# Routing products of a token: two fp32r matmuls with two weight pieces in place of three bf16 matmuls with three

## The chip, the cores and the metric

The kernel runs on one core of one Trainium2 chip. The metric is device time in microseconds of one execution, the median of several runs. The kernel before took 1241.64 us (three runs, 1239.46 to 1242.24).

## The reference, cut to what matters

256 tokens of width 1024 go through two transformer blocks. The second ends in a product-key expert layer (PEER), and the change lies there. Each token has 8 heads, each head picks 16 of 16384 experts (numbered i1 * 128 + i2), so that a token has 128 picks, each with a weight g out of a softmax:

```python
experts = i1 * PEER_NKEYS + i2                 # (tokens, 8 heads, 16)
g = jax.nn.softmax(top_s.astype(jnp.float32), axis=-1)
act = jax.nn.gelu(jnp.einsum('cd,ced->ce', xc, expert_u[ec]))
return jnp.einsum('ce,ced->cd', gc * act, expert_v[ec])
```

## The kernel before, in words

The kernel gathers no experts. It computes all 16384 activations of every token densely and multiplies them by a dense matrix of routing weights, which is zero where a token didn't pick an expert. For one token that 128x128 matrix (i1 by i2) is a product of two matrices made from one-hots: hot1 has for each of the 128 picks (on the partitions) a one at its i1, wgt a g at its i2; hot1 transposed times wgt, over the picks, gives the sum of g at each (i1, i2). A one-hot is exact in any type, g is not, so it is cut into pieces whose products are summed in PSUM: three of 8 bits in bf16.

Matmuls elsewhere use fp32r, a 4-byte type with fewer mantissa bits that TensorE takes in one pass. There both sides are split in a high part and the rest (w_hi and w_lo, h_hi and h_lo), with three products: hi by hi, hi by lo, lo by hi. The trace shows fp32r operands of matmuls as f32.

The expert layer on TensorE (PE) runs in this order:

- Tiles 0 to 47 of the 128 u tiles (128 experts each, all 256 tokens, D = 1024 in 8 chunks), by `u_tile` and then `wide_tile`. Meanwhile VectorE finds the picks (top-16). After tile 43 six transposes bring the picks into the layout with picks on partitions: sel_1, sel_2 (i1, i2) and sel_w[0] (g), all in PSUM.
- Tiles 48 to 111, one `u_tile` each (24 matmuls of 256 columns) followed by one `quad` (line 1093 and on): the routing products of four tokens, one PSUM bank, 64 quads for 256 tokens. This is the stage of the change.
- Tiles 112 to 127 as wide tiles, then the 128 v tiles, the residual and the last norm.

In the stage the engines do this for quad q, each in the order of its own program:

- VectorE, `one_hots(q)`: waits until quad q - 2 is done (two buffers), makes hot2 (line 2287) and hot1 (line 2288) by comparing iota with the spread indices, then two weight pieces hot2 * sel_w[x] (line 2291), 128x512 each. Then `weigh_early(q - 1)`: waits for quad q - 1 and weighs the activations of the tiles before 48 (line 2299).
- ScalarE: `high_u` (two halves of w_hi of the next tile, line 1207), `gelu` of the tile before, `third_weights` (line 1508: hot2 times sel_w2, four activations 128x128), `copy_quad` of an earlier quad into a staging buffer (line 1527), which SP's queue writes to memory.
- POOL: two halves of w_lo per tile (line 1634) and every eighth tile the load of a modulation row, which VectorE reduces (line 1818).
- PE, `quad`: waits for hot1_ready, wgt_ready and wgt2_ready, and runs 4 tokens x 3 pieces of matmuls, hot1 stationary (128x128), a weight piece moving (128 columns). The helper `mm` is line 691; all matmuls but transposes have this line in the profile. Every matmul has its own weight load (PEld).

Before the first quad VectorE cuts g into the three pieces, seven operations in a row (lines 2265 to 2276), from the PSUM tile sel_w[0] into sel_w[0], sel_w[1] (PSUM) and sel_w2 (SBUF).

Of the kernel before, what the change touches and what calls it, by code (L numbers as in the profile page):

```python
# [26 lines left out]
F32 = mybir.dt.float32  # L27
F32R = mybir.dt.float32r
BF16 = mybir.dt.bfloat16
U32 = mybir.dt.uint32  # L30
ALU = mybir.AluOpType
ACT = mybir.ActivationFunctionType
AX = mybir.AxisListType.X

P = 128
T = 256
# [15 lines left out]
GBANKS = (2, 3, 6, 7)  # L52
# [97 lines left out]
POOL_TILES = 48  # L150
# [8 lines left out]
COPY_LAG = 4  # L159
# [22 lines left out]
def block_program(nc, x_t, p_t, params, consts, weights, c_rows, mods, w2k, w2v, pe, keys, u_t, v_rows, final_rows,  # L182
                  bias_one, c_dram, bias_dram, g_dram, out_t):
    with ExitStack() as ctx:
        def sb(name, shape, dt=F32):
            return ctx.enter_context(nc.sbuf_tensor(name, shape, dt))

        def sem(name):
            return ctx.enter_context(nc.semaphore(name))

        psum = ctx.enter_context(nc.psum_tensor("psum", [P, 8, 512], F32))
        arena = sb("arena", [P, P, T])
        ring = sb("ring", [P, RING, D])
        xres = sb("xres", [P, KC, T])
# [1 line left out]
        w_lo = sb("w_lo", [P, 4, HSLOT], F32R)  # L196
        h_parts = sb("h_parts", [P, KC, 2, T], F32R)
        h_hi, h_lo = h_parts[:, :, 0, :], h_parts[:, :, 1, :]
        s_sb = sb("s_sb", [P, TT * 2 * HEADS * NKEYS])
        par = sb("par", [P, NPAR])  # L200
        ident = sb("ident", [P, P])
# [23 lines left out]
        def flat(a, n):  # L225
            return arena[:, a:a + n, :].rearrange("p a b -> p (a b)")
# [56 lines left out]

        ring_keys = flat(120, 4).rearrange("p (h k) -> p h k", h=HEADS)

        def quad_pair(region):
            return region.bitcast(BF16).rearrange("p (b t k) -> p b t k", b=2, t=4)

        hot1, hot2 = quad_pair(flat(112, 2)), quad_pair(flat(114, 2))
        wgt = [quad_pair(r) for r in (flat(116, 2), flat(118, 2), s_sb[:, 2304:2816])]  # L290
        sel_1, sel_2 = psum[:, 4, 0:T], psum[:, 4, T:2 * T]
        sel_w = [psum[:, 5, T * x:T * x + T] for x in range(2)]
        sel_w2, high_part, rest = (s_sb[:, T * x:T * x + T] for x in (0, 2, 3))
        piece = s_sb[:, T:T + T // 2].bitcast(BF16)


        def late_of(bank):
# [119 lines left out]
        sel_read = sem("sel_read")  # L417
        hot1_ready = sem("hot1_ready")
        wgt_ready = sem("wgt_ready")
        hot2_ready = sem("hot2_ready")  # L420
        wgt2_ready = sem("wgt2_ready")
        early_weighted = sem("early_weighted")
        route_done = sem("route_done")
        g_read = sem("g_read")
# [24 lines left out]
        for s in STEPS:  # L449
            k = s[0]  # L450
# [79 lines left out]
        for k in range(NSPLIT):  # L530
            s, i = SLOTS[SLOT_OF_SPLIT[k]]
# [4 lines left out]
            last = i == SLOTS_OF.get(s[-1], 1) - 1 or s[0] != "proj"  # L536
# [135 lines left out]
        def _(pe_):  # L672
# [17 lines left out]
            def mm(out, lhs, rhs, start, stop, **kw):  # L690
                return nc.tensor.matmul(out, lhs, rhs, start=start, stop=stop, **kw)  # L691
# [95 lines left out]
            for s in STEPS:  # L787
# [8 lines left out]
                elif kind == "norm":  # L796
                    k = s[1]
# [9 lines left out]
                    if k == 2:  # L807
                        for c in range(KC):
                            last = mm(psum[:, 7, 0:T], ones[:, :], blk(SQ + c), c == 0, c == KC - 1)
                        last.then_inc(x1_ssq, 1)  # L810
                elif kind == "proj" and s[1] in ROWS:
                    jobs, width, cols = ROWS[s[1]]
                    k0, slots = SPLIT[SLOT_AT[s]], SLOTS_OF.get(s[1], 1)
                    take, at, done = (take_v, VT, v_done) if jobs == 4 else (take_a, AT, a_done)
# [3 lines left out]
                    for x in range(2 * slots):  # L818
                        half = half_ready(k0 + x // 2, x % 2)
                        for j in range(jobs):  # L820
# [5 lines left out]
                            i, col = (j // 2, (j % 2) * T) if jobs == 4 else (j, 0)  # L826
                            for y in range(each):
                                c = x * each + y
                                t = slice(P * i, P * i + P)
# [4 lines left out]
                                last = mm(o, h_hi[:, c, t], w_lo[:, half, w], False, end)  # L834
# [14 lines left out]
                elif kind == "gates":  # L849
# [3 lines left out]
                    for i in range(TT):  # L853
                        last = nc.tensor.transpose(out[:, P * i:P * i + P], blk(GT)[:, P * i:P * i + P], ident[:, :])
                    last.then_inc(a_done, 1)
                elif kind == "scores":
                    p = s[1]
                    while pending:
                        rope_turn(pending.pop(0))
                    if p < 8:  # L860
# [3 lines left out]
                        b = p % 4  # L864
                        q, k = blk(base + b), blk(base + 4 + b)
                    else:
# [3 lines left out]
                        q, k = blk(NQ + (p - 8) // 2), blk(KS if p % 2 == 0 else KW)  # L870
# [3 lines left out]
                    for m in range(2):  # L874
                        r = slice(DH * m, DH * m + DH)
                        mm(out[:, m, 0:P], q[r, 0:P], k[r, 0:P], True, True)
                        last = mm(out[:, m, P:TRI], q[r, P:T], k[r, :], True, True)
                    last.then_inc(scores_done, 1)
                elif kind == "turn":
                    p = s[1]  # L880
# [7 lines left out]
                    for m in range(1 if p < 4 else 2):  # L888
                        for c in range(3):
                            last = nc.tensor.transpose(turned[:, m, c * P:c * P + P],  # L890
                                                       ex_of(p)[:, m, c * P:c * P + P], ident[:, :])
                    last.then_inc(turn_done, 1)
                elif kind == "pv":
                    p = s[1]
# [6 lines left out]
                    if p < 4:  # L901
                        v = flat(DV, 4).rearrange("p (i n) -> p i n", i=TT)
                        mm(out, v[:, 0, P * p:P * p + P], pt[:, 0, 0:T], True, False)
                        last = mm(out[:, P:T], v[:, 1, P * p:P * p + P], pt[:, 0, T:TRI], False, True)
                    elif p < 8:
                        v = flat(MV, 4).rearrange("p (i n) -> p i n", i=TT)
                        for i in range(TT):
                            for m in range(2):
                                o, at = out[DH * m:DH * m + DH, P * i:T], P * (p - 4) + DH * m
                                last = mm(o, v[:, i, at:at + DH], pt[:, m, T * i:T + P * i], i == 0, i == 1)  # L910
                    else:
                        pe_.wait_ge(a_read, filled("proj", "nv", TT - 1))
                        v = flat(NV, 2).rearrange("p (i n) -> p i n", i=TT)
                        for m in range(2):
                            mm(out[DH * m:DH * m + DH, :], bd[:, m, (p - 8) // 2, :], cpt[:, m, :], True, False)
                        for w, pp in ((0, pt_of(p - 1)), (1, pt)):
                            for i in range(TT):
                                for m in range(2):
                                    o, at = out[DH * m:DH * m + DH, P * i:T], P * w + DH * m
                                    last = mm(o, v[:, i, at:at + DH], pp[:, m, T * i:T + P * i], False, w == 1 and i == 1)  # L920
# [11 lines left out]
                elif kind == "merge":  # L932
                    pe_.wait_ge(max_done, 32)
                    for nb in range(KC):
                        k = SPLIT[SLOT_AT[s]] + nb
                        for ab in range(2):
# [3 lines left out]
                            for c4 in range(4):  # L940
                                c = 4 * ab + c4
                                part_ready(kind)(c)
                                last = split_mms(out, half, c4 * P, (h_hi[:, c, :], h_lo[:, c, :]), c4 == 0, c4 == 3)
# [22 lines left out]
                elif kind in ("cmpk1", "cmpv1"):  # L966
                    s = (kind[:4],)
# [3 lines left out]
                    if which == 0:  # L971
                        for g in range(2):
                            last = mm(out[DH * g:DH * g + DH, 0:CMP_PAD], w2s[0], h1[0][:, g, :], True, True)
# [6 lines left out]
                elif kind == "cmps":  # L980
# [5 lines left out]
                    for i in range(TT):  # L986
                        for r in range(4):
                            for g in range(2):
                                at = (i * 4 + r) * CMP_PAD
# [92 lines left out]
            for k in range(3):  # L1082
                for i in range(TT):
                    at = ((k % 2) * TT + i) * P
# [5 lines left out]
            def quad(s, q, first):  # L1090
                pe_.wait_ge(hot1_ready, q + 1)
                pe_.wait_ge(wgt_ready, q + 1)
                pe_.wait_ge(wgt2_ready, q + 1)
                if not first:
                    pe_.wait_ge(g_read, q - 3)
                elif s < 2:
                    pe_.wait_ge(u_summed, POOL_TILES - 1 + s - WIDE_FROM)
                for j in range(4):
                    for x in range(3):
                        last = mm(psum[:, GBANKS[s], j * P:j * P + P], hot1[:, s % 2, j, :], wgt[x][:, s % 2, j, :], x == 0, x == 2)  # L1100
                last.then_inc(route_done, 1)

            for s in range(4):
# [81 lines left out]
        def _(act):  # L1185
# [313 lines left out]
            act.wait_ge(topk_step, SOFT_STEP)  # L1499
            nc.scalar.activation(blk(106), blk(106), ACT.Exp).then_inc(soft_exp, 1)  # L1500
            wide_loop(SOFT_TILE, POOL_TILES, WIDE_EARLY, WIDE_FROM)
            act.wait_ge(sel_read, 6)

            def third_weights(s, q):
                act.wait_ge(hot2_ready, q + 1)
                for t in range(4):
                    col = sel_w2[:, 4 * q + t:4 * q + t + 1] if isinstance(q, int) else sel_w2[:, bass.ds(q * 4 + t, 1)]
                    last = nc.scalar.activation(wgt[2][:, s % 2, t, :], hot2[:, s % 2, t, :], ACT.Copy, scale=col)  # L1508
                last.then_inc(wgt2_ready, 1)

            for s in range(COPY_LAG):
                high_u(s, POOL_TILES + s, False)
                if s < 2:
                    copy_wide(WIDE_EARLY[s + 2], POOL_TILES - 2 + s)
                for n in ((4, 3), (2,), (1,), ())[s]:
                    gelu_wide(POOL_TILES - n, POOL_TILES - n + 1 - WIDE_FROM)
                if s >= 2:
                    gelu(s + 2, POOL_TILES + s - 2)
                third_weights(s, s)

            def copy_quad(s, q, more):

# [7 lines left out]
            for s in range(4):  # L1530
                high_u(s, first + s, False)
                gelu(s + 2, first + s - 2)
                third_weights(s, COPY_LAG + s)
                copy_quad(s, s, None)
            with act.Fori(first // 4 + 1, (POOL_TILES + QUADS) // 4) as it:
                for s in range(4):
                    high_u(s, it * 4 + s, False)
                    gelu(s + 2, it * 4 + s - 2)
                    third_weights(s, it * 4 + s - POOL_TILES)
                    copy_quad(s, it * 4 + s - first, it - first // 4)  # L1540
            for s in range(COPY_LAG):
                n = POOL_TILES + QUADS + s
# [247 lines left out]
        def _(dve):  # L1790
# [471 lines left out]
            last.then_inc(topk_step, 1)  # L2262
            sum_next(SEL_TILE)
            dve.wait_ge(sel_done, 1)
            v.tensor_copy(piece, sel_w[0]).then_inc(sel_read, 1)
            dve.wait_ge(sel_read, 1)
            v.tensor_copy(high_part, piece).then_inc(sel_read, 1)
            dve.wait_ge(sel_read, 2)
            v.tensor_tensor(rest, sel_w[0], high_part, ALU.subtract).then_inc(sel_read, 1)
            dve.wait_ge(sel_read, 3)  # L2270
            v.tensor_copy(sel_w[0], high_part)
            v.tensor_copy(piece, rest).then_inc(sel_read, 1)
            dve.wait_ge(sel_read, 4)
            v.tensor_copy(sel_w[1], piece).then_inc(sel_read, 1)
            dve.wait_ge(sel_read, 5)
            v.tensor_tensor(sel_w2, rest, sel_w[1], ALU.subtract).then_inc(sel_read, 1)
            dve.wait_ge(sel_read, 6)

            def spread(row, q):
                return bc(row[:, 4 * q:4 * q + 4].unsqueeze(2), [P, 4, P])  # L2280
# [280 lines left out]
```

## Time and profile before

| | us |
|---|---|
| median of the runs | 1241.64 |
| the profiled execution's own time | 1240.11 |
| its span in the trace | 1238.3 |
| PE busy | 1194.8 (96%) |
| VectorE busy | 910.8 (74%) |
| ScalarE busy | 782.8 (63%) |
| POOL busy | 567.5 (46%) |

The span runs from the first instruction to the last. PE's busy time is that of its matmuls, PEld's that of the weight loads beside them. The granted clock is a share of 2.4 GHz. A row of the chain of waits is followed back from the last instruction, always to what released it. Starts and lengths in a timeline are in us, and the list of instructions by group has its means in ns. Matmuls are pipelined: the recorded length of one (0.22 to 0.40 us) is longer than the distance to the next, so their pace is read from starts.

### The profile page before, as it was taken

The page shows a single profiled execution, that of the slowest core. Times are in us where ns is not written, and L with a number is a line of the kernel's source. Part 1 is how long each engine was busy: PE and PEld are TensorE (multiplying, and loading weights), DVE is VectorE, ACT ScalarE, POOL GpSimd, SP SyncE. Part 2 cuts the span into 40 slices and gives each one's busy share as a digit, 9 for nine tenths or more (in the row PEclk, how much of TensorE's full clock was granted, in tenths as well). Part 3 has the DMA queues.
Part 4 walks back from the last instruction along what each step waited for, and adds up shares of the span by engine and source line. Part 5 has one row for each costly group of instructions (what it writes and reads, how often), then busy time and mean ns, then how long its engine had stood idle before and what let it go on. Part 6 is the DMA issues. An engine that isn't in the chain of part 4 may idle for free.

```text
span 1238.3 us, 26848 instructions
## 1 busy us (share of the span) xinstructions
PE 1194.8 (96%) x8352; PEld 1078.4 (87%) x8352; DVE 910.8 (74%) x1889; ACT 782.8 (63%) x1784; POOL 567.5 (46%) x505
## 2 busy tenths in 40 slices
PE   8999999988897999999999999999999999999997
PEld 8989988988887999888999999998888888888885
DVE  5776768889575839997788888861676767686776
ACT  5446676465765555667887788876655555555554
POOL 3664543435464348998877777779200000000000
PEclk9999999999989999999999999999999999999999
DMA  6668656538633445555666666667676676767663
GB/s 238 225 205 297 231 195 199 171 119 300 245 128 120 135 123 173 185 187 184 197 213 210 198 202 215 201 209 274 198 247 203 192 259 191 256 196 259 192 197 103
DMA packets 85829, 249.88 MB, mean 202 GB/s; under 512 B 8019, under 2 KB 29692, under 8 KB 84988
## 3 DMA queue, kind: packets, MB, share of 16 engines
q1 hardware_dynamic: 77356, 209.62, 53.3%
q0 software_dynamic: 8400, 39.34, 8.6%
q8 instruction: 38, 0.62, 0.2%
q14 instruction: 35, 0.29, 0.1%
HBM read 237.38 MB, written 13.12 MB: 202 GB/s over the span
## 4 chain that ended last, share of the span: by engine, by line
PE 86%; DVE 7%; ACT 3%; issue 3%; DMA 1%; POOL 1%; DVEq 0%; ACTq 0%; SPq 0%; POOLq 0%
PE psum L691 85%; DVE w_lo L1804 1%; DVE s_sb L1818 1%; ACT w_hi L1207 1%; DMA ring<-v_rows 1%; DVE arena L1857 1%; PE psum L890 0%; DVE rstd L1798 0%; ACT arena L1366 0%; ACT arena L1190 0%; DVE arena L2013 0%; DVE xres L1938 0%; POOL arena L1717 0%; DVE arena L1919 0%; ACT L1366 0%
## 5 line engine op out<-in xcount | busy, mean ns | idle before, releaser
L691 PE MATMUL psum<-h_parts,w_hi 128*128 128x256 f32 (+1 forms) x3216 | 678.6, 304 | 20.7 <-DVE w_lo L1804 7.2
L1634 POOL TENSOR_TENSOR w_lo<-ring,w_hi 128x512 fp32r<-128x512 f32 x368 | 492.3, 1349 | 273.5 <-ACT w_hi L1207 264.8
L1207 ACT ACTIVATE w_hi<-ring 128x512 fp32r<-128x512 f32 x734 | 445.1, 627 | 255.9 <-PE psum L691 245.6
L691 PEld LDWEIGHTS psum<-h_parts,w_hi 128*128 128x128 f32 x3216 | 517.4, 192 | 56.7 <-issue 21.9
L691 PE MATMUL psum<-h_parts,w_lo 128*128 128x256 f32 x1832 | 518.3, 283 | 0.0
L691 PEld LDWEIGHTS psum<-h_parts,w_lo 128*128 128x128 f32 x1832 | 351.2, 192 | 0.0
L691 PE MATMUL psum<-w_hi,h_parts 128*128 128x512 f32 (+1 forms) x1184 | 346.3, 376 | 3.9 <-DVE w_lo L1804 1.9
L691 PEld LDWEIGHTS psum<-w_hi,h_parts 128*128 128x128 f32 x1184 | 216.7, 188 | 47.1 <-issue 6.7
L1804 DVE TENSOR_TENSOR w_lo<-ring,w_hi 128x512 fp32r<-128x512 f32 x238 | 188.5, 793 | 83.7 <-ACT w_hi L1207 83.0
L691 PE MATMUL psum<-w_lo,h_parts 128*128 128x512 f32 (+1 forms) x592 | 221.8, 375 | 0.0
L2331 DVE TENSOR_TENSOR w_lo<-ring,w_hi 128x512 fp32r<-128x512 f32 x128 | 88.5, 691 | 61.4 <-ACT w_hi L1207 57.7
L691 PEld LDWEIGHTS psum<-w_lo,h_parts 128*128 128x128 f32 x592 | 111.4, 188 | 20.0
L1757 POOL DMA_DIRECT2D s_sb<-routing_weights x5 | 2.7, 545 | 243.7 <-DVE arena L2317 243.7
L1508 ACT ACTIVATE s_sb<-arena,s_sb 128x128 bf16<-128x128 bf16 x256 | 81.8, 392 | 46.9 <-DVE arena L2287 46.9
L691 PE MATMUL psum<-arena 128*128 128x128 bf16 (+7 forms) x916 | 96.9, 268 | 3.2 <-ACT s_sb L1457 1.5
L1190 ACT ACTIVATE arena<-psum 128x256 f32<-128x256 f32 x98 | 36.6, 378 | 98.3 <-PE psum L691 95.1
L2291 DVE TENSOR_TENSOR arena<-arena,psum 128x512 bf16<-128x512 bf16 x128 | 81.6, 677 | 0.0
L691 PEld LDWEIGHTS psum<-arena 128*128 128x128 bf16 (+4 forms) x916 | 66.8, 131 | 13.1 <-issue 3.7
L1818 DVE CUSTOM_DVE_ANT_0 s_sb<-arena,s_sb,par 128x1024 f32<-128x1024 f32 x40 | 70.8, 1770 | 0.0
L2145 DVE TENSOR_TENSOR arena<-psum,arena 128x256 f32<-128x256 f32 x56 | 23.4, 419 | 47.7 <-ACT arena L1469 47.4
L2299 DVE TENSOR_TENSOR arena<-psum,arena 128x192 f32<-128x192 f32 x64 | 22.8, 356 | 46.5 <-PE psum L691 43.2
L2323 DVE TENSOR_TENSOR h_parts<-arena,h_parts 128x256 fp32r<-128x256 f32 x128 | 53.6, 419 | 0.0
(214 smaller groups left out, 1000.0 us busy)
## 6 DMA issues: line engine op xcount, KB each, us to landing
ring<-u_t SPq DMA_DIRECT2D x128, 512.0 KB, 3.7
ring<-v_rows SPq DMA_DIRECT2D x128, 512.0 KB, 3.7
ring<-weights SPq DMA_DIRECT2D x115, 512.0 KB, 4.2
arena<-mods POOLq DMA_DIRECT2D x48, 512.0 KB, 5.7
routing_weights<-s_sb SPq DMA_DIRECT2D x32, 320.0 KB, 4.2
s_sb<-routing_weights POOLq DMA_DIRECT2D x5, 2048.0 KB, 9.8
bias_rows<-bias_row POOLq DMA_DIRECT2D x1, 1536.0 KB, 12.7
xres<-x_t SPq DMA_DIRECT2D x2, 512.0 KB, 4.6
```

What stands on the lines that cost most here:

```text
L691: return nc.tensor.matmul(out, lhs, rhs, start=start, stop=stop, **kw)
L1190: nc.scalar.activation(dst, src, func, **kw).then_inc(a_read, 1)
L1207: nc.scalar.activation(w_hi[:, half, :], src, ACT.Copy).then_inc(hi_done, 1)
L1508: last = nc.scalar.activation(wgt[2][:, s % 2, t, :], hot2[:, s % 2, t, :], ACT.Copy, scale=col)
L1634: nc.gpsimd.tensor_tensor(w_lo[:, half, :], src, w_hi[:, half, :].bitcast(F32), ALU.subtract)\
L1804: v.tensor_tensor(w_lo[:, half, :], src, w_hi[:, half, :].bitcast(F32), ALU.subtract)\
L1818: v.tensor_tensor_reduce(spare, src, c, 1.0, pcol("b_mod", m), ALU.mult, ALU.add, mod[:, m:m + 1])\
L2145: v.tensor_tensor(arena[:, n, :], psum[:, bank, T:2 * T], arena[:, n, :], ALU.add).then_inc(u_summed, 1)
L2291: last = v.tensor_tensor(wgt[x][:, q % 2, :, :], hot2[:, q % 2, :, :], spread(sel_w[x], q), ALU.mult)
L2299: v.tensor_tensor(a, early_of(psum[:, GBANKS[q % 4], :]), a, ALU.mult).then_inc(early_weighted, 1)
L2323: v.tensor_tensor(h_lo[:, s % 4, :], arena[:, n, :], h_hi[:, s % 4, :].bitcast(F32), ALU.subtract)\
L2331: v.tensor_tensor(w_lo[:, half, :], ring[:, (NSLOT + P + s) % RING, HSLOT:D], w_hi[:, half, :].bitcast(F32), ALU.subtract).then_inc(lo1_do ...
```

## The change

Each product of a token is made of two matmuls in fp32r, with two pieces of 12 bits. hot1 and both weight tiles become fp32r (4 bytes), hot2 stays bf16. The buffers move to fit: hot1 takes blocks 112 to 115 of the arena, wgt_0 blocks 116 to 119, wgt_1 the start of s_sb, hot2 the place in s_sb where the third piece was. ScalarE's `third_weights`, its semaphore and PE's wait for it are gone. The cut into pieces has four VectorE operations where it had seven.

```diff
-        hot1, hot2 = quad_pair(flat(112, 2)), quad_pair(flat(114, 2))
-        wgt = [quad_pair(r) for r in (flat(116, 2), flat(118, 2), s_sb[:, 2304:2816])]
+        hot2 = s_sb[:, 2304:2816].bitcast(BF16).rearrange("p (b t k) -> p b t k", b=2, t=4)
+        hot1, wgt_0, wgt_1 = (nc.alloc_sbuf_tensor_at(name, [P, 2, 4, P], F32R, offset=at) for name, at in
+                              (("hot1", arena_at + 112 * T * 4), ("wgt_0", arena_at + 116 * T * 4), ("wgt_1", s_at)))
+        wgt = wgt_0, wgt_1
+        high_part = nc.alloc_sbuf_tensor_at("high_part", [P, T], F32R, offset=s_at + 2816 * 4)[:, :]
+        rest = s_sb[:, 2816 + T:2816 + 2 * T]
...
             def quad(s, q, first):
                 pe_.wait_ge(hot1_ready, q + 1)
                 pe_.wait_ge(wgt_ready, q + 1)
-                pe_.wait_ge(wgt2_ready, q + 1)
...
                 for j in range(4):
-                    for x in range(3):
-                        last = mm(psum[:, GBANKS[s], j * P:j * P + P], hot1[:, s % 2, j, :], wgt[x][:, s % 2, j, :], x == 0, x == 2)
+                    for x in range(2):
+                        last = mm(psum[:, GBANKS[s], j * P:j * P + P], hot1[:, s % 2, j, :], wgt[x][:, s % 2, j, :], x == 0, x == 1)
...
-            act.wait_ge(sel_read, 6)
-
-            def third_weights(s, q):
-                act.wait_ge(hot2_ready, q + 1)
-                for t in range(4):
-                    col = sel_w2[:, 4 * q + t:4 * q + t + 1] if isinstance(q, int) else sel_w2[:, bass.ds(q * 4 + t, 1)]
-                    last = nc.scalar.activation(wgt[2][:, s % 2, t, :], hot2[:, s % 2, t, :], ACT.Copy, scale=col)
-                last.then_inc(wgt2_ready, 1)
...
-            v.tensor_copy(piece, sel_w[0]).then_inc(sel_read, 1)
+            v.tensor_copy(high_part, sel_w[0]).then_inc(sel_read, 1)
             dve.wait_ge(sel_read, 1)
-            v.tensor_copy(high_part, piece).then_inc(sel_read, 1)
+            v.tensor_tensor(rest, sel_w[0], high_part.bitcast(F32), ALU.subtract).then_inc(sel_read, 1)
             dve.wait_ge(sel_read, 2)
-            v.tensor_tensor(rest, sel_w[0], high_part, ALU.subtract).then_inc(sel_read, 1)
+            v.tensor_copy(sel_w[0], high_part.bitcast(F32))
+            v.tensor_copy(sel_w[1], rest).then_inc(sel_read, 1)
             dve.wait_ge(sel_read, 3)
-            v.tensor_copy(sel_w[0], high_part)
-            v.tensor_copy(piece, rest).then_inc(sel_read, 1)
-            dve.wait_ge(sel_read, 4)
-            v.tensor_copy(sel_w[1], piece).then_inc(sel_read, 1)
-            dve.wait_ge(sel_read, 5)
-            v.tensor_tensor(sel_w2, rest, sel_w[1], ALU.subtract).then_inc(sel_read, 1)
-            dve.wait_ge(sel_read, 6)
```

The three calls of `third_weights` in ScalarE's program go with it.

## Rows read from the trace of the kernel before

**Rows 1.** The page: busy us, share, instructions; the chain; one costly group.

```profile
PE 1194.8 (96%) x8352; PEld 1078.4 (87%) x8352; DVE 910.8 (74%) x1889; ACT 782.8 (63%) x1784; POOL 567.5 (46%) x505
...
PE psum L691 85%; DVE w_lo L1804 1%; DVE s_sb L1818 1%; ACT w_hi L1207 1%; DMA ring<-v_rows 1%; DVE arena L1857 1%; PE psum L890 0%; DVE rstd L1798 0%; ACT arena L1366 0%; ACT arena L1190 0%; DVE arena L2013 0%; DVE xres L1938 0%; POOL arena L1717 0%; DVE arena L1919 0%; ACT L1366 0%
...
L1804 DVE TENSOR_TENSOR w_lo<-ring,w_hi 128x512 fp32r<-128x512 f32 x238 | 188.5, 793 | 83.7 <-ACT w_hi L1207 83.0
```

**Rows 2.** 603 to 831 us: busy PE, PEld, DVE, ACT, POOL, clock, DMA, GB/s.

```profile
603.00:831.00 228.00, 228.00 (x2277) 225.29 (x2276) 183.26 (x327) 180.80 (x501) 171.71 (x134) 1.00 0.67 206
```

**Rows 3.** Waits from 603 to 831 us: total us, times, longest.

```profile
POOL w_lo L1634 <- ACT w_hi L1207: 56.3, 62, 1.8
ACT s_sb L1508 <- DVE arena L2287: 46.9, 48, 2.4
DVE arena L2299 <- PE psum L691: 40.7, 48, 0.9
```

**Rows 4.** PE's timeline (start, length, in us): first and last quad begin.

```profile
602.97 0.29 PE L691 MATMUL psum<-arena 128*128 128x128 bf16 x2
...
830.61 0.29 PE L691 MATMUL psum<-arena 128*128 128x128 bf16 x2
```

**Rows 5.** PE's timeline around one quad.

```profile
700.53 0.29 PE L691 MATMUL psum<-arena 128*128 128x128 bf16 x2
...
701.15 0.22 PE L691 MATMUL psum<-s_sb,arena 128*128 128x128 bf16 x1
701.18 0.48 PE L691 MATMUL psum<-h_parts,w_hi 128*128 128x256 f32 x2
701.50 0.28 PE L691 MATMUL psum<-h_parts,w_lo 128*128 128x256 f32 x1
701.62 0.40 PE L691 MATMUL psum<-h_parts,w_hi 128*128 128x256 f32 x2
701.86 0.28 PE L691 MATMUL psum<-h_parts,w_lo 128*128 128x256 f32 x1
```

**Rows 6.** Timeline of the weight loads at the end of that quad.

```profile
701.15 0.30 PEld L691 LDWEIGHTS psum<-h_parts,w_hi 128*128 128x128 f32 x2
```

**Rows 7.** PE's timeline in a wide tile, and at a plain fp32 matmul.

```profile
834.87 0.40 PE L691 MATMUL psum<-h_parts,w_hi 128*128 128x512 f32 x1
835.11 0.28 PE L691 MATMUL psum<-h_parts,w_lo 128*128 128x256 f32 x1
...
977.59 1.88 PE L691 MATMUL psum<-arena,ones 128*128 128x512 f32 x4
```

**Rows 8.** PE's timeline at the six transposes after tile 43.

```profile
587.31 0.81 PE L1085 MATMUL psum<-ident,arena 128*128 128x128 f32 x6
```

**Rows 9.** Groups by line and shape, 603 to 831 us: busy us, mean ns.

```profile
L691 PEld LDWEIGHTS psum<-h_parts,w_hi 128*128 128x128 f32 x1008 | 156.6, 192 | 0.0
L1508 ACT ACTIVATE s_sb<-arena,s_sb 128x128 bf16<-128x128 bf16 x248 | 79.3, 392 | 46.9 <-DVE arena L2287 46.9
L2291 DVE TENSOR_TENSOR arena<-arena,psum 128x512 bf16<-128x512 bf16 x124 | 79.0, 677 | 0.0
L691 PEld LDWEIGHTS psum<-arena 128*128 128x128 bf16 x510 | 36.7, 98 | 2.8
L2299 DVE TENSOR_TENSOR arena<-psum,arena 128x192 f32<-128x192 f32 x63 | 22.4, 356 | 44.0 <-PE psum L691 40.7 <-ACT arena L1474 2.5
L1818 DVE CUSTOM_DVE_ANT_0 s_sb<-arena,par 128x1024 f32<-128x1024 f32 x8 | 14.1, 1760 | 0.0
```

**Rows 10.** Groups of VectorE by line and shape, from 590 us on.

```profile
L2331 DVE TENSOR_TENSOR w_lo<-ring,w_hi 128x512 fp32r<-128x512 f32 x128 | 88.5, 691 | 61.4 <-ACT w_hi L1207 57.7
L2317 DVE TENSOR_TENSOR arena<-arena,s_sb 128x512 f32 x24 | 25.3, 1052 | 0.0
```

**Rows 11.** VectorE's timeline: last operation of the cut, weights of quad 0.

```profile
594.36 0.42 DVE L2276 TENSOR_TENSOR s_sb<-s_sb,psum 128x256 f32<-128x256 f32 x1
...
596.01 1.27 DVE L2291 TENSOR_TENSOR arena<-arena,psum 128x512 bf16<-128x512 bf16 x2
```

More of the change, by code:

```diff
@@ L191, in block_program @@
         psum = ctx.enter_context(nc.psum_tensor("psum", [P, 8, 512], F32))
+        arena_at = -(-nc.sbuf_base // 32) * 32
         arena = sb("arena", [P, P, T])
@@ L198, in block_program @@
         h_hi, h_lo = h_parts[:, :, 0, :], h_parts[:, :, 1, :]
+        s_at = -(-nc.sbuf_base // 32) * 32
         s_sb = sb("s_sb", [P, TT * 2 * HEADS * NKEYS])
@@ L284, in block_program @@
         ring_keys = flat(120, 4).rearrange("p (h k) -> p h k", h=HEADS)
-        def quad_pair(region):
-            return region.bitcast(BF16).rearrange("p (b t k) -> p b t k", b=2, t=4)
-        hot1, hot2 = quad_pair(flat(112, 2)), quad_pair(flat(114, 2))
-        wgt = [quad_pair(r) for r in (flat(116, 2), flat(118, 2), s_sb[:, 2304:2816])]
+        hot2 = s_sb[:, 2304:2816].bitcast(BF16).rearrange("p (b t k) -> p b t k", b=2, t=4)
[4 more added lines that the diff above has]
+        rest = s_sb[:, 2816 + T:2816 + 2 * T]
         sel_1, sel_2 = psum[:, 4, 0:T], psum[:, 4, T:2 * T]
         sel_w = [psum[:, 5, T * x:T * x + T] for x in range(2)]
-        sel_w2, high_part, rest = (s_sb[:, T * x:T * x + T] for x in (0, 2, 3))
-        piece = s_sb[:, T:T + T // 2].bitcast(BF16)
         def late_of(bank):
@@ L420, in block_program @@
         hot2_ready = sem("hot2_ready")
-        wgt2_ready = sem("wgt2_ready")
         early_weighted = sem("early_weighted")
@@ L1518, in _ @@
                     gelu(s + 2, POOL_TILES + s - 2)
-                third_weights(s, s)
             def copy_quad(s, q, more):
@@ L1532, in _ @@
                 gelu(s + 2, first + s - 2)
-                third_weights(s, COPY_LAG + s)
                 copy_quad(s, s, None)
@@ L1538, in _ @@
                     gelu(s + 2, it * 4 + s - 2)
-                    third_weights(s, it * 4 + s - POOL_TILES)
                     copy_quad(s, it * 4 + s - first, it - first // 4)
```

## The prediction

> **What bounds the kernel now.** I read the page first. TensorE is busy for 96% of the span and carries the chain of waits, 85% of the span at the one line that issues matmuls (L691); VectorE is at 74%, ScalarE at 63% [rows 1]. The changed instructions sit in one stage, the 64 steps in which PE runs an expert tile (24 fp32r matmuls of 256 columns) and then a quad (routing products of four tokens). So I read that stage alone: the busy times between 603 and 831 us, then who waits for whom there. PE is busy for all 228.00 us at a granted clock of 1.00, the 2.4 GHz level [rows 2]. In the list of waits PE doesn't appear at all: POOL waits 56.3 us for ScalarE's w_hi, ScalarE 46.9 us for VectorE's one-hots, VectorE 40.7 us for PE [rows 3]. The others run at PE's pace, and nothing that they do is on the path.
>
> The first quad starts at 602.97 us, the last at 830.61 us; between are 63 periods, so a period is 227.64 / 63 = 3.613 us [rows 4]. It splits as follows. Inside the expert tile one matmul starts at 701.50, two in the row of 701.62, the next at 701.86: three in 0.36 us, 0.12 us each, and 24 of them make 2.88 us [rows 5]. The quad's first matmul starts at 700.53, its twelfth at 701.15: 0.62 us for eleven steps of 0.056 us [rows 5]. From that twelfth start to the next expert tile is the remaining 3.613 - 2.88 - 0.62 = 0.11 us. The rows show what this 0.11 is: the fp32r weight load begins at 701.15 with the last bf16 matmul [rows 6]; the matmul behind it is recorded as lasting too long (0.48 for the pair where the next pair has 0.40), and counting back from 701.50 in steps of 0.12 puts its real start at 701.26 [rows 5]. So an fp32r load of 128 columns needs about 0.11 us before its matmul may go, and it can't begin before the previous matmul has taken the array. Behind a matmul of 256 columns (0.12 us) that is hidden; behind one of 128 columns it isn't.
>
> **The change, part by part.** *PE, the quads.* Twelve bf16 products of 128 columns become eight fp32r products of 128 columns, in 64 quads. The trace has no fp32r product with fewer than 256 columns, so its pace needs bounds. From above: 0.12 us, the pace with 256 columns [rows 5]. From below: half of that, 0.06 us, if the pace were columns alone; 512 columns take 0.24 us (834.87 to 835.11) and 256 take 0.11 to 0.12, which looks like time by columns [rows 7]. Between them lie the nearest rows by shape: transposes with a 128x128 fp32 stationary side and 128 columns. Six of them lie within 0.81 us, and one alone lasts between 0.22 us (a bf16 product) and 0.28 us (one of 256 columns), so their starts are 0.106 to 0.118 us apart [rows 8, 5]. The exposed load gave the same number in another way. I take 0.11 us: the eight products are bound by their weight loads, not by their columns.
>
> The quad from first to last start is then 7 x 0.11 = 0.77 us in place of 0.62. The step out of it into the expert tile stays 0.11 us (the same load, just as exposed), the step into it stays 0.12. Per period +0.15 us (0.147 with the unrounded 0.623), times 64: +9.4 us. With 0.107 it would be 7 x 0.107 - 0.623 = 0.126, +8.1 us; with 0.12 it is +13.9 us. So fewer products cost more: four fewer per quad, but each waits for a load twice as long as the step of the products that go. The loads' own rows say so: 98 ns for bf16 against 192 ns for fp32 tiles [rows 9].
>
> The Trainium skill has this rule in "TensorE: Matmul & The Clock Gate", section "Weight-path perf modes": the fast weight load applies to 128 weights when the type isn't FP32, and section "LDWEIGHTS" puts a plain load at P/1.2 ns, 106.7 for 128 columns. The exposed load of 0.11 us agrees. By that figure alone the sum would be an estimate of 7 x 0.1067 - 0.623 = 0.124 us per period, +7.9 us.
>
> *ScalarE* loses the third weights: 4 x 64 activations of 0.392 us or so, 79.3 us in the stage, and its wait of 46.9 us for the one-hots [rows 9, 3]. It had 180.8 busy of 228 us [rows 2], and PE never waited for it; this is worth 0. *PE's semaphore wait* for the third weights goes: 0, since it never ended late.
>
> *VectorE* keeps four operations of 128x512 per quad. Their outputs (hot1, both weights) are 4 bytes wide rather than 2. The two with bf16 inputs take 677 ns now [rows 9]. fp32r outputs of 128x512 elsewhere take 691 ns, in a stretch, and 793 ns as the mean of one line over the run [rows 10, 1]. Per period VectorE has 4 x 0.677 + 0.356 + 8 modulations x 1.76 / 64 = 3.28 us [rows 9]; with 0.691 it has 3.34, under 3.76, so it stays hidden: 0. With 0.793 it would be 3.75, just level. The wait order also holds: the one-hots of quad q+1 are made while PE is in the expert tile ahead of quad q, a whole period ahead, so VectorE may be 3 us late before PE notices.
>
> *The split of the weights* before the first quad falls from seven VectorE operations, the last at 594.36 us and 0.42 long, to four [rows 11]: one or two us earlier. But the first quad starts at 602.97 [rows 4], nearly six us after VectorE's weights of quad 0 are done (596.01 + 1.27) [rows 11]. Hidden: 0. No DMA, queue or ring changes; loads of u tiles follow PE's slower pace.
>
> **Sum.** Against the profiled execution (1240.11 us, span 1238.3): 1240.11 + 9.4 = 1249.5. That execution lies 1.5 us below the median of the three runs (1241.64), from which the sum is 1251.0. I take 1250.
>
> **Rivals.** (a) *The products are bound by columns (faster).* Place: the quad; the mechanism is that the fp32r load hides in full behind 128 columns. Pace 0.06: 8 x 0.06 = 0.48 against 0.62 + 0.11 = 0.73 us, -0.25 x 64 = -16 us: 1225 (-13 if the step out stays at 0.11). It decides for the faster side once the pace is under about 0.62 / 7 = 0.089 us. For it: time by columns at 256 and 512. Against it: the exposed 0.11 and the transposes. 8%. The Trainium skill, same page, section "Back-to-back issue gap", gives N/2.4 + 2.5 ns for any type; by it the estimate would be 8 x 55.8 ns per quad, about -18 us. The bf16 quads follow it (0.056), the 0.24 us of 512 fp32r columns does not quite.
>
> (b) *Short fp32r products lose the one-pass rate.* Nothing in the trace shows one under 256 columns, and plain fp32 matmuls are slow here: one of 512 columns shows as four records over 1.88 us [rows 7]. If each product took four bf16 steps, 4 x 0.056 = 0.223 us, the quad has 8 x 0.223 = 1.79 for 0.73: +1.06 x 64 = +67 us: 1308. As four full passes with a load each (4 x 0.11 x 8 = 3.52 us for 0.73) it would be +178 us. Against it: at 256 columns fp32r shows as one record and 0.12 us. 8%, nearly all at the first price.
>
> (c) *VectorE becomes the bound.* With fp32r outputs beyond 0.80 us each its period passes PE's. The dearest 128x512 rows of VectorE take 1.05 us [rows 10]: 4 x 1.05 + 0.356 + 0.22 = 4.78 us, +1.17 x 64 = +75 us; at 0.82 it would be 3.86, +16 us. The 691 ns rows speak against it. 4%.
>
> (d) *The load hides half*, a pace of 0.089 us, so that it comes out even: 2%.
>
> **Numbers.** The forecast has 78%, and its own spread (0.107 to 0.12 per product, and 1 to 2 us between executions) is 1247 to 1257; I widen to 1245 to 1262 for a step into or out of the quad that costs a little more. Outside that lie (a), most of (b) and the dear end of (c). Within 0.2% (2.5 us) is what can't be told from no change. Faster 0.08 (a), same 0.02 (d), slower 0.90 (the forecast, b and c).
>
> **What would show it.** Period of the quads 3.75 to 3.77 us in place of 3.613, constant over all 64; matmuls of the quad 0.11 us apart, recorded as fp32; PE still without a wait in the stage and at clock 1.00; ScalarE's busy time down by about 80 us with no gain; VectorE's operations within 0.70 us. I am wrong if the quad's matmuls stand 0.06 us apart (a) or over 0.2 (b), if PE shows waits for VectorE (c), or if the granted clock in the stage falls.

## The result

The changed kernel takes 1250.95 us (median of four runs, 1248.19 to 1251.05) against 1241.09 us before (1239.46 to 1242.24): ratio 1.0076, 95% interval 1.0064 to 1.0087, so 8 to 11 us slower. The forecast was 1250. The medians differ by 9.9 us. The profiled execution took 1251.05 us with a span of 1249.1 us, against 1240.11 and 1238.3.

The page of the changed kernel, busy us, share and count by engine, answers to [rows 1]:

```profile
PE 1205.3 (96%) x8096; PEld 1092.3 (87%) x8096; DVE 911.0 (73%) x1886; ACT 717.7 (57%) x1528; POOL 562.7 (45%) x505
```

256 matmuls fewer and 10.5 us more of TensorE's time; ScalarE has 65 us less to do, and the kernel is none the faster for it. The stage, with the busy columns of [rows 2], is full of TensorE's work as before, at the same granted clock, and in the list of waits (603 to 840 us, against [rows 3]) TensorE doesn't appear. ScalarE has traded its third weights for waiting on TensorE (119.8 us):

```profile
603.00:831.00 228.00, 228.00 (x1936) 228.00 (x1935) 177.35 (x314) 112.39 (x241) 161.59 (x130) 1.00 0.65 201
```

```profile
ACT w_hi L1206 <- PE psum L691: 119.8, 126, 1.4
POOL w_lo L1621 <- ACT w_hi L1206: 66.7, 108, 1.1
DVE arena L2280 <- PE psum L691: 49.8, 54, 1.0
DVE arena L2280 <- ACT arena L1473: 2.7, 1, 2.7
```

TensorE's timeline (start, length) shows where the time went. The first quad and the last against [rows 4], and one quad with what stands around it against [rows 5]:

```profile
604.09 1.01 PE L691 MATMUL psum<-wgt,hot 128*128 128x128 f32 x8
...
841.81 0.67 PE L691 MATMUL psum<-wgt,hot 128*128 128x128 f32 x5
```

```profile
702.08 0.28 PE L691 MATMUL psum<-h_parts,w_lo 128*128 128x256 f32 x1
702.20 1.01 PE L691 MATMUL psum<-wgt,hot 128*128 128x128 f32 x8
703.05 0.45 PE L691 MATMUL psum<-h_parts,w_hi 128*128 128x256 f32 x2
703.33 0.28 PE L691 MATMUL psum<-h_parts,w_lo 128*128 128x256 f32 x1
```

(The row at 841.81 is cut by the edge of the stretch that was asked for; its start counts.) The period is (841.81 - 604.09) / 63 = 3.773 us, where it was 3.613: +0.160 us, times 64 = +10.2 us. A quad with its step out takes 3.773 - 2.88 = 0.893 us in place of 0.73, or 0.112 us per product. The weight loads' timeline shows them in one row without a gap. This is the row of the changed kernel that answers to [rows 6]. A load's record is 0.192 us long, so the starts of the eight lie within 0.98 - 0.19 = 0.79 us, 0.11 apart: like those of matmuls, the records are longer than the steps, so the step, and not the record, is taken as the time that a load costs.

```profile
702.08 0.98 PEld L691 LDWEIGHTS psum<-wgt,hot 128*128 128x128 f32 x8
702.99 0.30 PEld L691 LDWEIGHTS psum<-h_parts,w_hi 128*128 128x128 f32 x2
```

The groups of the stage (603 to 843 us; busy us and mean ns) show the other terms, against [rows 9]: fp32r outputs cost VectorE nothing (677 to 679 ns).

```profile
L2272 DVE TENSOR_TENSOR wgt<-s_sb,psum 128x512 fp32r<-128x512 bf16 x124 | 79.1, 678 | 0.0
L691 PEld LDWEIGHTS psum<-wgt,hot 128*128 128x128 f32 x512 | 62.8, 192 | 0.0
L2269 DVE TENSOR_TENSOR hot<-iota,psum 128x512 fp32r<-128x512 f32 x62 | 42.1, 679 | 0.0
L2268 DVE TENSOR_TENSOR s_sb<-iota,psum 128x512 bf16<-128x512 f32 x62 | 42.0, 677 | 0.0
```

The spans differ by 10.8 us, of which the stage explains 10.2. The first quad starts 1.1 us later, and the part behind the stage is 0.5 us shorter. The 1.1 us is there before any changed instruction runs: the six transposes of [rows 8] start at 587.31 us before and at 588.53 after, 1.2 us later.

```profile
588.53 0.82 PE L1085 MATMUL psum<-ident,arena 128*128 128x128 f32 x6
```

### The profile page after: what moved, and what is told of

Same layout as the page of the kernel before. It is cut to its first block, busy times and chain, and to the rows that moved or that the text cites. A ratio compares the mean times of both kernels' runs of the same rounds, so it can differ in the third digit from the quotient of the medians.

```text
span 1249.1 us, 25809 instructions
## 1 busy us (share of the span) xinstructions
PE 1205.3 (96%) x8096; PEld 1092.3 (87%) x8096; DVE 911.0 (73%) x1886; ACT 717.7 (57%) x1528; POOL 562.7 (45%) x505
## 4 chain that ended last, share of the span: by engine, by line
PE 83%; DVE 7%; issue 3%; ACT 3%; POOL 3%; POOLq 0%; DVEq 0%; ACTq 0%
PE psum L691 83%; POOL w_lo L1621 2%; DVE s_sb L1805 1%; ACT w_hi L1206 1%; DVE w_lo L1791 1%; DVE arena L1844 1%; PE psum L890 0%; DVE rstd L1785 0%; ACT arena L1365 0%; ACT arena L1189 0%; DVE arena L2000 0%; DVE xres L1925 0%; POOL arena L1704 0%; DVE arena L1906 0%; ACT L1365 0%
## 5 line engine op out<-in xcount | busy, mean ns | idle before, releaser
L1206 ACT ACTIVATE w_hi<-ring 128x512 fp32r<-128x512 f32 x734 | 453.0, 630 | 377.6 <-PE psum L691 369.1
L1621 POOL TENSOR_TENSOR w_lo<-ring,w_hi 128x512 fp32r<-128x512 f32 x368 | 487.4, 1329 | 289.9 <-ACT w_hi L1206 278.9
L1791 DVE TENSOR_TENSOR w_lo<-ring,w_hi 128x512 fp32r<-128x512 f32 x238 | 188.5, 793 | 81.8 <-ACT w_hi L1206 81.1
L2272 DVE TENSOR_TENSOR wgt<-s_sb,psum 128x512 fp32r<-128x512 bf16 x128 | 81.6, 678 | 0.0
L691 PE MATMUL psum<-wgt,hot 128*128 128x128 f32 x512 | 64.6, 269 | 0.0
L691 PEld LDWEIGHTS psum<-wgt,hot 128*128 128x128 f32 x512 | 62.8, 192 | 0.0
L1561 ACT ACTIVATE h_parts<-arena 128x256 fp32r (+1 forms) x128 | 51.5, 402 | 0.1
```

What stands on the lines that cost most here:

```text
L1206: nc.scalar.activation(w_hi[:, half, :], src, ACT.Copy).then_inc(hi_done, 1)
L1561: nc.scalar.activation(h_hi[:, s, :], arena[:, n, :], ACT.Copy).then_inc(act_hi, 1)
L1621: nc.gpsimd.tensor_tensor(w_lo[:, half, :], src, w_hi[:, half, :].bitcast(F32), ALU.subtract)\
L1791: v.tensor_tensor(w_lo[:, half, :], src, w_hi[:, half, :].bitcast(F32), ALU.subtract)\
L2272: last = v.tensor_tensor(wgt[x][:, q % 2, :, :], hot2[:, q % 2, :, :], spread(sel_w[x], q), ALU.mult)
```

## The experiments

Each changes the quads alone. The theory to be tested is that a matmul with a stationary side of 128 fp32r columns can't follow the one before it by less than 0.112 us, the time of its load. The rivals are the cost of columns, a fixed price of each short fp32r matmul whatever its load, and something outside TensorE. In a timeline like rows are joined and carry the form of the first, and a row at the edge of the stretch that was asked for is cut; only its start counts.

**e1: ScalarE's part alone.** The kernel before without the third weights on ScalarE, TensorE's twelve products kept.

```diff
-                pe_.wait_ge(wgt2_ready, q + 1)
...
-    last = mm(..., hot1[:, s % 2, j, :], wgt[x][:, s % 2, j, :], x == 0, x == 2)
+    last = mm(..., hot1[:, s % 2, j, :], wgt[x % 2][:, s % 2, j, :], x == 0, x == 2)
...
-                third_weights(s, s)          # and the other two calls
```

> The kernel before with ScalarE's third weights left out: the second piece stands in for the third in the matmuls, so TensorE keeps its twelve bf16 products per quad (the routing weights come out wrong by the third piece). My theory (only the pace of TensorE counts in the stage, and nobody else is waited for): no change, period of the quads 3.613 us, 1241 us, ScalarE's busy time down by about 80 us. Rival (the change has a gain on ScalarE's side, hidden under its loss on TensorE): faster by more than 2.5 us, period under 3.613.

Measured: 1241.68 us, ratio to before 0.9999 (0.9989 to 1.0009). TensorE's timeline, first and last quad:

```profile
604.52 0.84 PE L691 MATMUL psum<-arena 128*128 128x128 bf16 x12
...
832.16 0.45 PE L691 MATMUL psum<-arena 128*128 128x128 bf16 x5
```

The period is 227.64 / 63 = 3.613 us, to the last digit that of before. ScalarE's busy time falls from 782.8 to 716.7 us, by 66 us where about 80 were expected. This work is worth nothing in the stage, and no gain hides in the change's result.

```profile
PE 1193.7 (96%) x8352; PEld 1076.2 (87%) x8352; DVE 912.9 (74%) x1889; ACT 716.7 (58%) x1528; POOL 562.5 (45%) x505
```

**e2: the number of products alone.** The kernel before with two bf16 pieces, eight products.

```diff
-                    for x in range(3):
-                        last = mm(..., x == 0, x == 2)
+                    for x in range(2):
+                        last = mm(..., x == 0, x == 1)
...
-                third_weights(s, s)          # and the other two calls
```

> The kernel before with the third bf16 piece left out everywhere (routing weights keep 16 bits): eight bf16 products per quad, the same number as after the change, in the 2-byte type. My theory (a bf16 product costs 0.056 us, an fp32r one 0.112): 4 x 0.056 = 0.22 us less per period than before, period 3.39 us, -14.3 us: 1227 us, 24 us under the changed kernel. Rival (a quad of eight products costs what it does after the change, whatever the type, by waits around it): period 3.77, about 1251 us.

Measured: 1225.83 us, ratio 0.9871 (0.9855 to 0.9888).

```profile
603.53 0.62 PE L691 MATMUL psum<-arena 128*128 128x128 bf16 x8
...
816.47 0.51 PE L691 MATMUL psum<-arena 128*128 128x128 bf16 x6
```

212.94 / 63 = 3.380 us: eight bf16 products cost 0.23 us less per period than twelve, and 0.393 us less than the eight fp32r products of the changed kernel. So going from three pieces to two is worth about -15 us, and the 4-byte type took +25 us in return. That is the change's result in two halves.

**e5: half the loads, the same columns.** The changed kernel with the products of two tokens in one matmul of 256 columns.

```diff
-                for j in range(4):
+                for j in (0, 2):
                     for x in range(2):
-                        last = mm(psum[:, GBANKS[s], j * P:j * P + P], hot1[:, s % 2, j, :], wgt[x][:, s % 2, j, :], ...)
+                        last = mm(psum[:, GBANKS[s], j * P:(j + 2) * P], hot1[:, s % 2, j, :],
+                                  wgt[x][:, s % 2, j:j + 2, :].rearrange("p t k -> p (t k)"), ...)
```

> The changed kernel with its fp32r routing products taken in pairs of tokens: four matmuls of 256 columns in place of eight of 128, the same columns in all and half the weight loads (both tokens of a pair get the one-hot of the first, so the routing weights are wrong). Theory of the loads: a load of 0.112 us is hidden behind 256 columns, a product costs 0.12, the step out of the quad too: period 28 x 0.12 = 3.36 us, -0.41 x 64 = -26 us against the changed kernel, about 1225 us. Rival (fp32r columns stream at half rate when a matmul has 128 of them, or by 4-byte reads): the columns cost the same, period between 3.6 and 3.77, 1240 to 1251 us.

Measured: 1224.66 us, ratio 0.9861 (0.9845 to 0.9878).

```profile
604.37 0.64 PE L691 MATMUL psum<-wgt,hot 128*128 128x256 f32 x4
...
816.05 0.64 PE L691 MATMUL psum<-wgt,hot 128*128 128x256 f32 x4
```

211.68 / 63 = 3.360 us, 28 x 0.12 exactly. The same 1024 fp32r columns per quad take 0.48 us with four loads and 0.89 with eight. Time by columns at a fixed rate is out. A slow rate of columns in matmuls of 128 alone would fit this run too, and so would a fixed price per short matmul; e3 and e4 bear on these.

**e3: half the columns in four products, the same loads.** The changed kernel with the second piece's products cut to 64 moving columns.

```diff
-                        last = mm(psum[:, GBANKS[s], j * P:j * P + P], hot1[:, s % 2, j, :], wgt[x][:, s % 2, j, :], ...)
+                        n = DH if x else P                # DH is 64
+                        last = mm(psum[:, GBANKS[s], j * P:j * P + n], hot1[:, s % 2, j, :], wgt[x][:, s % 2, j, 0:n], ...)
```

> The changed kernel with the second piece's products cut to 64 of their 128 moving columns, the weight loads as they are (half of the low piece is left out). Theory of the loads (each product of 128 or fewer columns waits 0.112 us for its load of 128 stationary columns): nothing changes, period 3.77 us, 1251 us. Rival (the time is by moving columns, 128 of them at 0.112 us): four products of a quad cost 0.056 less each, period 3.55 us, -14 us, 1237 us.

Measured: 1250.56 us, ratio to before 1.0080 (1.0064 to 1.0097), where the changed kernel has 1.0076.

```profile
604.06 0.98 PE L691 MATMUL psum<-wgt,hot 128*128 128x128 f32 x8
...
841.36 0.98 PE L691 MATMUL psum<-wgt,hot 128*128 128x128 f32 x8
```

237.30 / 63 = 3.767 us, 0.006 under the changed kernel: a quarter of the moving columns is gone, and nothing with it. The list of groups has the 256 products with 64 moving columns, which the rows above join with the others:

```profile
L691 PE MATMUL psum<-wgt,hot 128*128 128x64 f32 x256 | 58.7, 246 | 0.0
```

This speaks against a slow rate of columns, but not yet against a fixed price per matmul.

**e4: half the load in four products, the same moving columns.** The second piece's products with 64 stationary columns.

```diff
-                        last = mm(psum[:, GBANKS[s], j * P:j * P + P], hot1[:, s % 2, j, :], wgt[x][:, s % 2, j, :], ...)
+                        n = DH if x else P
+                        last = mm(psum[0:n, GBANKS[s], j * P:j * P + P], hot1[:, s % 2, j, 0:n], wgt[x][:, s % 2, j, :], True, True)
```

> The changed kernel with the second piece's products cut to 64 of their 128 stationary columns, all 128 moving columns kept (the low piece overwrites the high one in half of the rows, so the routing weights are wrong). Theory of the loads: a load of 64 columns takes half, 0.056 us, about the 0.06 that the moving columns need, so four products of a quad cost 0.05 less each: period 3.57 us, -13 us, about 1238 us. Rival (time by moving columns): nothing changes, period 3.77 us, 1251 us.

Measured: 1237.76 us, ratio to before 0.9970 (0.9957 to 0.9982).

```profile
604.39 0.80 PE L691 MATMUL psum<-wgt,hot 128*128 128x128 f32 x8
...
828.25 0.46 PE L691 MATMUL psum<-wgt,hot 128*128 128x128 f32 x4
```

223.86 / 63 = 3.553 us, 0.220 below the changed kernel: 0.055 us less for each of four products with half the stationary columns. The records of the loads shrink with them, from 190 to 138 ns, where e3 left them at 192:

```profile
L691 PEld LDWEIGHTS psum<-wgt,hot 128*128 128x128 f32 x256 | 45.7, 190 | 0.0
L691 PEld LDWEIGHTS psum<-wgt,hot 128*64 128x64 f32 x256 | 35.3, 138 | 0.0
```

Against e3, this says which side sets the pace of a product with 128 stationary columns: the stationary one. A fixed price per matmul would have left the time as it was, so it is out as well, by this run alone. A product with 64 stationary columns is left with 0.112 - 0.055 = 0.057 us, the pace of a bf16 product of 128 moving columns. So its load takes 0.057 us at most; either side may set that pace. The edit also makes each of the four products start a new sum and write 64 rows of PSUM, which no run tests by itself.

**e6: two pieces in a 2-byte type.** An fp16 piece holds 11 bits, so two hold 22, near the 24 that the change has by its two pieces of 12; no run here measures how many bits are kept. The weights (0 to 1) are scaled by 4096 ahead of the cut, to keep the low piece away from fp16's smallest numbers, and back where VectorE and ScalarE read the product. The diff is against the kernel before, main lines only.

```diff
+F16 = mybir.dt.float16
+G_SCALE = 4096.0
...
-        def quad_pair(region):
-            return region.bitcast(BF16).rearrange(...)
+        def quad_pair(region, dt=F16):
+            return region.bitcast(dt).rearrange(...)
-        hot1, hot2 = quad_pair(flat(112, 2)), quad_pair(flat(114, 2))
+        hot1, hot2 = quad_pair(flat(112, 2)), quad_pair(flat(114, 2), BF16)
...
+            v.tensor_scalar(sel_w2, sel_w[0], G_SCALE, None, ALU.mult).then_inc(sel_read, 1)
...
-                v.tensor_tensor(a, early_of(...), a, ALU.mult)
+                v.scalar_tensor_tensor(a, early_of(...), 1.0 / G_SCALE, a, ALU.mult, ALU.mult)
...
-                nc.scalar.activation(dst, late_of(...), ACT.Copy)
+                nc.scalar.activation(dst, late_of(...), ACT.Copy, scale=1.0 / G_SCALE)
```

The products are eight as in e2, and the third weights are gone.

> Two pieces as in the change, but in fp16 (11 bits each, 22 together, the weights scaled by 4096 ahead of the cut and back where the product is read): eight fp16 products per quad, hot1 in fp16, hot2 in bf16, no third weights. My theory (the load is dear for 4-byte types alone): a product costs 0.056 us as in bf16, period 3.39 us, -14 us against before: 1227 us, and 24 us under the changed kernel, ratio to before 0.9885. Rival (only bf16 has the short load): 0.112 per product, period 3.77 us, 1251 us.

Measured: 1226.43 us, ratio 0.9876 (0.9859 to 0.9892).

```profile
604.29 0.62 PE L693 MATMUL psum<-arena 128*128 128x128 f16 x8
...
817.23 0.62 PE L693 MATMUL psum<-arena 128*128 128x128 f16 x8
```

212.94 / 63 = 3.380 us, the period of bf16. Its groups by line (603 to 818 us) show the loads at the 98 ns of bf16 where fp32r has 192, and the scaling for nothing: 353 ns for the operation that [rows 9] has at 356.

```profile
L2287 DVE SCALAR_TENSOR_TENSOR arena<-psum,arena 128x192 f32<-128x192 f32 x64 | 22.6, 353 | 27.6 <-PE psum L693 25.5 <-ACT arena L1475 2.1
L693 PEld LDWEIGHTS psum<-arena 128*128 128x128 f16 x512 | 28.8, 98 | 2.8
```

This is a version that beats both kernels: 15 us (1.1 to 1.4%) under the one before, 24.5 us under the changed one, with pieces of 22 bits together. e2 has the same period with pieces of 16 bits together.

## Why the prediction was right

| step | predicted | measured |
|---|---|---|
| only TensorE's pace counts in the stage | no wait of TensorE | none; e1's time is 0.9999 of that before |
| pace of an fp32r product of 128 columns | 0.11 us, bounds 0.06 and 0.12 | 0.112 |
| step out of the quad | stays 0.11 | not measured alone; with the eight products 0.893 us in place of 0.88 |
| period of the quads | 3.75 to 3.77 us | 3.773 |
| the stage | +9.4 us | +10.2 |
| VectorE's fp32r outputs | 0.68 to 0.69 us, hidden | 0.678, 0.679 |
| cut of the weights | hidden | hidden: quad 0's weights are done at 596.35 us, the quad starts at 604.09 |
| ScalarE's busy time | about -80 us, worth 0 | -65, worth 0 |

The number that carried it was the exposed load: a step of 0.11 us between a product of 128 columns and a matmul behind it, found in the kernel before, where one such step stood in every period [rows 5, 6]. The change makes eight of them. Eight steps of 0.11 are 0.88 us where 0.893 were measured: 0.013 x 64 = 0.8 us, the difference between +9.4 and +10.2. The transposes (0.106 to 0.118 us) were the right rows to bound it by; the 256-column pace (0.12) was near too, but by chance if columns set it, as the doubled time of 512 columns suggests [rows 7].

One reading was too high and cost nothing. VectorE's 3.28 us per period adds up recorded lengths, and these overlap: the busy time of [rows 2] gives 183.26 / 228 x 3.613 = 2.90 us. VectorE had more room than the prediction gave it, and rival (c) was further off.

Rival (a), time by columns, is refuted from both sides: e5 halves the loads and gains 0.41 us per period, e3 takes away a quarter of the columns and gains 0.006. Its best argument, that 256 and 512 columns stand in the ratio 1 to 2 [rows 7], was true of matmuls whose load is hidden, and said nothing of those where it isn't. The formula of the Trainium skill that was weighed for it ("TensorE: Matmul & The Clock Gate", section "Back-to-back issue gap") is that section's gap of a matmul without its weight load; for fp32r at N = 128 the measured 0.112 us is twice that and decides. For a stream of loads and matmuls the same section of the Trainium skill gives about 81 ns at N = 128, which the prediction didn't weigh; the runs show 56 ns in bf16 and 112 in fp32r, neither of them 81. The Trainium skill's rules on the weight load, on the same page (P/1.2 ns in section "LDWEIGHTS", no fast load for FP32 in section "Weight-path perf modes"), agree with the runs: P/1.2 is 106.7 ns for 128 columns, where 112 were measured, and 53.3 for 64, where e4's 64 columns fewer take off 55. That fp32r gets no fast load is seen here in the load records, 192 ns against 98 in bf16 [rows 9].

Rival (b), a lost one-pass rate for short fp32r products, would have needed 0.22 us a product; a product took 0.112, and each shows as one record. Rival (c), VectorE as the bound, would show as waits of TensorE for VectorE, and there are none. Rival (d), a half-hidden load with a pace of 0.089 us, is out by the same 0.112.

ScalarE's -65 us in place of -80 was a size that I got wrong and that cost nothing. It is all the third weights' doing, since e1, which takes away nothing else, has -66. Their group had 81.8 us over the run, but records of ScalarE that follow each other directly overlap by about 0.1 us, and busy time counts an overlap once. With the third weights gone ScalarE waits between operations and fewer of them overlap: two w_hi in one row took 1.14 us before, and each alone 0.63 after.

The kernel before, and then the changed one:

```profile
707.61 1.14 ACT L1207 ACTIVATE w_hi<-ring 128x512 fp32r<-128x512 f32 x2
```

```profile
702.40 0.63 ACT L1206 ACTIVATE w_hi<-ring 128x512 fp32r<-128x512 f32 x1 [0.81 <-PE psum L691]
```

## What to carry to other kernels

In a train of matmuls with a load each, count each as the longer of its moving columns and its stationary load: here 128 stationary columns cost 0.112 us in fp32r and are hidden behind 256 moving columns, not behind 128. With 128 moving columns a product of 2-byte pieces (0.056 us, bf16 or fp16) costs half, so three of them (0.168) are cheaper than two in fp32r (0.224). With 256 moving columns two fp32r products take 0.24 us by e5; what three bf16 products take there no run shows. e5 is no way out here, since every token needs a one-hot of its own. Two fp16 pieces with a scale came within 0.6 us of two bf16 pieces (e6, e2). Work taken from an engine that TensorE never waits for (65 us here) buys nothing, so look at the list of waits before counting it.

## What the runs showed of the hardware that was not expected

- With 128 stationary columns in fp32r, the stationary side sets the pace of short products: a period falls by 0.220 us for 4 x 64 stationary columns fewer (e4), and by 0.006 us for 4 x 64 moving columns fewer (e3). In bf16 and fp16 the same widths run at half the step (e2, e6). No run has the 4-byte type on one side alone.
- In the quads' operations VectorE writes 128x512 elements in 675 to 680 ns whether the output is bf16, fp16 or fp32r.
- A modulation reduce of VectorE (128x1024, eight of them in the stage) took 1760 ns before, 1970 after and about 2357 in e2 and e6 on average, and TensorE waited for none of them. The rows below show what its length goes with. In 61 of the 64 such operations of the eight kernels it ends 1.08 us (1.078 to 1.086) after the end of the w_lo operation of POOL that was under way when it began: 709.60 and 710.68 us before, 715.72 and 716.80 after, 703.75 and 704.83 in e2. In the other three (the first in e2, e5 and e6) none was under way. In the kernel before, POOL's next w_lo, which began during the reduce, took 2.27 us in place of 1.30. The two engines seem to take turns; no run tests it.

The kernel before:

```profile
708.31 1.30 POOL L1634 TENSOR_TENSOR w_lo<-ring,w_hi 128x512 fp32r<-128x512 f32 x1 [1.06 <-ACT w_hi L1207]
708.91 1.77 DVE L1818 CUSTOM_DVE_ANT_0 s_sb<-arena,par 128x1024 f32<-128x1024 f32 x1
709.56 2.27 POOL L1634 TENSOR_TENSOR w_lo<-ring,w_hi 128x512 fp32r<-128x512 f32 x1
```

The changed kernel:

```profile
714.43 1.29 POOL L1621 TENSOR_TENSOR w_lo<-ring,w_hi 128x512 fp32r<-128x512 f32 x1 [0.15 <-ACT w_hi L1206]
714.84 1.96 DVE L1805 CUSTOM_DVE_ANT_0 s_sb<-arena,par 128x1024 f32<-128x1024 f32 x1
```

e2:

```profile
702.45 1.30 POOL L1623 TENSOR_TENSOR w_lo<-ring,w_hi 128x512 fp32r<-128x512 f32 x1
702.48 2.35 DVE L1807 CUSTOM_DVE_ANT_0 s_sb<-arena,par 128x1024 f32<-128x1024 f32 x1
```
